# Moving three pieces of work inside the prefix of a hybrid SSD/gMLP trunk: the split of h, the squares of x, the exponential of dt

### What does this kernel compute?

```python
h = rmsnorm(x, norm1_g[l]) * (1 + sc1) + sh1
proj = h @ w_in
z, xbc, dt_raw, gm = jnp.split(proj, ...)
xbc = jax.nn.silu(causal_dwconv(xbc, conv_w, conv_b))          # 4 taps
dt = jax.nn.softplus(dt_raw + dt_bias)
a = -jnp.exp(a_log)
a_cs = jnp.cumsum(dt * a, axis=-1)
decay_st = jnp.exp(a_cs[..., -1:] - a_cs)
states = jnp.einsum("bclgn,bclgrp->bcgrpn", bc, xc * decay_st[..., None])
```

### Which lines change?

GpSimd does `split_h(r)` ahead of `reduce(r + 1)` in its loop. ScalarE's `squares_x(r + 2)` moves to i = 6 of every prefix tile but the last (it was at i = 1, in tile 0 at i = 4). ScalarE's `dt_exp_of(r)` moves from i = 1 to i = 0, except in tile 0, where it stays at i = 1. No work is added or removed.

```diff
             low_w(3)
             for r in range(1, R + 1):
                 norm_h(r)
+                split_h(r)
                 if r < R:
                     reduce(r + 1)
-                split_h(r)
...
                 if q:
                     silu(q - 1)
+                if i == (0 if r else 1):
+                    dt_exp_of(r)
                 if r < R:
-                    if i == 1:
-                        dt_exp_of(r)
                     if q == 2:
                         high_w(3)
                     if q == 4:
-                        squares_x(2)
                         high_w(4)
                     at = i - (5 if r == 0 else 2)
                     if 0 <= at < 4:
                         high_h(r + 1, (2 * at, 2 * at + 1))
-                    if i == 1 and 0 < r < R - 1:
+                    if i == 6 and r < R - 1:
                         squares_x(r + 2)
                     if i == DECAY_AT[r]:
                         act.wait_ge(dec_mm, r + 1)
...
                 else:
                     if i == 1:
-                        dt_exp_of(r)
                         high_s(1)
```

### Where does the old version spend its time?

One profiled execution on the slowest core, in us unless ns is written; L12 is line 12 of the kernel. 1 busy time (PEld: TensorE's weight loads), 2 busy tenths in 40 slices (PEclk: granted clock), 3 DMA queues, 4 the chain that ended last, 5 costly groups with the idle time before them and its releaser, 6 DMA issues.

```text
span 807.5 us, 16265 instructions; the slowest of 8 cores (797.9 to 807.5 us)
## 1 busy us (share of the span) xinstructions
PE 730.8 (91%) x5449; PEld 675.7 (84%) x5449; DVE 556.7 (69%) x1131; ACT 401.2 (50%) x623; POOL 222.9 (28%) x221
## 2 busy tenths in 40 slices
PE   3796898989898999989999999989997999999992
PEld 1355787979797988989989797979997999999992
DVE  2566867878786478877766876497887766665443
ACT  3236638374656546374474532453655554544440
POOL 0024645171625244233252486550000000000000
PEclk9898799999999999989999999999999999999996
DMA  8953131514030330315220324624541645546522
GB/s 235 331 175 106 54 109 50 164 47 131 28 99 8 92 121 31 127 54 185 78 79 28 104 106 126 202 92 158 191 176 65 243 164 201 169 140 174 184 73 53
DMA packets 23168, 99.98 MB, mean 124 GB/s; under 512 B 1968, under 2 KB 11440, under 8 KB 13744
## 3 DMA queue, kind: packets, MB, share of 16 engines
q1 hardware_dynamic: 23088, 98.95, 37.7%
HBM read 97.89 MB, written 1.06 MB: 123 GB/s over the span
## 4 chain that ended last, share of the span: by engine, by line
PE 72%; DVE 12%; issue 8%; ACT 4%; DMA 1%; DVEq 1%; POOL 0%; ACTq 0%; SPq 0%; POOLq 0%
PE banks L1476 53%; PE banks L1637 2%; PE bank L1476 2%; PE banks L1611 2%; PE banks L1563 2%; PE bank L1525 2%; DMA ada_raw<-ada_first 1%; DVE acc L1030 1%; ACT L634 1%; DVE dt_p L918 1%; PE banks L1672 1%; PE banks L1695 1%; PE bank L1551 1%; DVE y_lo L1233 1%; DVE dt_b L907 1%
## 5 line engine op out<-in xcount | busy, mean ns | idle before, releaser
L1476 PE MATMUL banks<-h_hi,wx_hi 128*128 128x260 f32 (+1 forms) x640 | 196.3, 307 | 6.6 <-DVE wx_lo L1016 6.6
L1476 PE MATMUL banks<-h_lo,wx_hi 128*128 128x260 f32 (+1 forms) x640 | 186.4, 291 | 0.0
L1476 PE MATMUL banks<-h_hi,wx_lo 128*128 128x260 f32 (+1 forms) x640 | 186.2, 291 | 0.0
L1030 DVE SCALAR_TENSOR_TENSOR acc<-banks,vecs_sb,acc 128x256 f32<-128x256 f32 (+1 forms) x246 | 117.5, 478 | 67.2 <-ACT acc L611 58.3
L1476 PE MATMUL banks<-h_hi,w_hi 128*128 128x258 f32 (+1 forms) x528 | 154.9, 293 | 4.9 <-DVE w_lo L1016 4.3
L1476 PE MATMUL banks<-h_hi,w_lo 128*128 128x258 f32 (+1 forms) x528 | 150.0, 284 | 0.0
L1476 PE MATMUL banks<-h_lo,w_hi 128*128 128x258 f32 (+1 forms) x528 | 149.9, 284 | 0.0
L1476 PEld LDWEIGHTS banks<-h_hi,wx_hi 128*128 128x128 f32 x640 | 126.0, 197 | 10.0 <-issue 9.5
L1476 PEld LDWEIGHTS banks<-h_lo,wx_hi 128*128 128x128 f32 x640 | 126.4, 197 | 2.3 <-issue 2.2
L1476 PEld LDWEIGHTS banks<-h_hi,wx_lo 128*128 128x128 f32 x640 | 126.0, 197 | 0.0
L547 ACT ACTIVATE w_hi<-raw 128x2048 fp32r<-128x2048 f32 (+1 forms) x59 | 103.9, 1760 | 21.6 <-PE banks L1476 17.6
(11 more groups left out here) (309 smaller groups left out, 1490.8 us busy)
## 6 DMA issues: line engine op xcount, KB each, us to landing
raw<-units SPq DMA_DIRECT2D x64, 1024.0 KB, 6.0
raw<-units SPq DMA_DIRECT2D x16, 704.0 KB, 4.9
ada_raw<-ada_first SPq DMA_DIRECT2D x8, 1024.0 KB, 19.2
x_raw<-x_pre SPq DMA_DIRECT2D x7, 1040.0 KB, 9.9
x_raw<-x_own SPq DMA_DIRECT2D x1, 1048.0 KB, 7.6
x<-x_own SPq DMA_DIRECT2D x1, 1032.0 KB, 12.8
out<-x SPq DMA_DIRECT2D x4, 258.0 KB, 5.5
wsT<-ws_t SPq DMA_DIRECT2D x1, 512.0 KB, 4.9
```

The costliest lines, as they stand in the source:

```text
L1030: ins = V.scalar_tensor_tensor(out=a[:, 0:t], in0=bank[q % 3][:, lo:lo + t], scalar=vec("cw", 12 * (2 - back) + j), in1=a[:, 0:t], op0=ALU ...
L1476: ins = T.matmul(out, w, a, start=first and n == 0, stop=last and n == 2)
```

### How long did it take before?

| | |
|---|---|
| time, median of 3 runs | 808.64 us (808.44 to 857.69) |
| profiled execution: time, span | 808.86 us, 807.5 us |
| PE busy | 730.8 us, 91% |
| DVE busy | 556.7 us, 69% |
| ACT busy | 401.2 us, 50% |
| POOL busy | 222.9 us, 28% |
| mean granted clock of TensorE, slowest core | 0.962 |
| prefix, tiles 0 to 6 | about 60 to 338 us of the span |

### Did it help?

The edit cost 2.0% of the run time.

The changed kernel took 825.71 us (median of 6 runs, 820.55 to 874.19), the kernel before 808.54 us beside it (6 runs); the ratio is 1.0195, 95% interval 1.0163 to 1.0228. So it is slower, by about 2%, where 811 us was forecast. In some executions two cores or more show a lower mean clock than the others (mostly 0.92 to 0.93, at times 0.80 to 0.90, where the others have 0.95 to 0.97) and take longer, so the medians are of all executions, the ratios leave the slowest of them out, and for the experiments the spans of the other, undisturbed, cores are given beside. The profiled executions took 808.86 us before and 822.13 us after, 13.3 us apart.

What follows compares the result with a forecast made beforehand. TensorE was taken to bound the prefix. From 808.6 us, less 16 gained, plus 12.5 for statistics waits and 8 for tile 0, came 813, lowered to 811 for VectorE's catching up; range 799 to 820.

Steps and rivals of the forecast that it cites:

- VectorE would fall less behind, worth 16 us: Prefix tiles: earlier exponential and sums off the dt chain save 2.5 us in tiles 1-5, 3.5 in 6, 7, start of 0.
- TensorE would wait at the statistics, 2.5 us in each of five tiles: Statistics matmul: squares behind tile 6's tap delay GpSimd's sums, so TensorE waits for them, 12.5 us in all.
- The start of the sums: Tile 3: GpSimd's sums start after output tile 6's tap (0.5 us), SiLU (0.4) and squares (1.9).
- The way to a faster kernel that the prediction named: GpSimd slows VectorE's chain more than counted, 4.5 us per tile return, sums run unhindered: about 797 us; over 2% faster 0.05.
- Tile 0 would wait nearly 10 us, 8 of them new: Tile 0: sums stand behind the whole split; TensorE waits nearly 10 us, 1.5 replacing its present split wait.
- The stall lets VectorE catch up, hence 811 and not 813: Prefix tiles: TensorE's stall gives VectorE time to catch up, so the summed 813 us was lowered to 811.
- the first term: The 16 us gain from VectorE falling less behind with taps and dt chain in the prefix tiles.

### Why was the prediction wrong?

The main cause of the measured outcome: the sums of squares, which GpSimd makes for the next tile but one, now come so late that TensorE, which works in order, stands at the statistics matmul for 26.8 us in five of six prefix tiles, and each of these waits is followed by matmuls at half clock. When GpSimd's sums were made half as long (four of the eight squares left out, every instruction else kept in its place), the wait fell to 9.7 us and the median span of the eight cores from 817.6 to 792.1 us. When TensorE took the statistics one output tile later, the wait fell to 11.3 us and the median span of the cores whose clock was not lowered ("undisturbed" below) to 800.3. Two steps of the prediction failed: the cost of the slower clock stood in it at nothing, and the waits at the statistics were too short in it, since the sums take longer at their new place.

- *VectorE would fall less behind, worth 16 us.* Borne out: TensorE's waits for VectorE's weighted tokens (xdec) and for dt times a (da) fell from 22.3 to 6.9 us on the same core, 15.4 us. The stall did not buy this: with the statistics one output tile later, most of the stall was gone and these waits stayed at 7.1 us. The earlier exponential by itself, on the kernel before, gave about 7 us of time (0.9919 of the time before) with only 3.7 us less of these waits.
- *TensorE would wait at the statistics, 2.5 us in each of five tiles.* Right in mechanism, mis-sized. The start of the sums was forecast well: 2.8 us after the tap of the seventh output tile, by measurement from 239.76 to 242.60. Their length was not: 4.8 us were taken from a place where VectorE had taps and 32-column dt steps beside them, and at the new place they took 5.6 to 6.6 us beside VectorE's adasum (its 1024-column running sum for the modulation) in four tiles. The waits were 3.4 to 4.4 us in four tiles and none in the fifth, where TensorE has 3.3 us of other products ahead of the statistics and the sums took 4.8: 16.6 us in place of 12.5. The way to a faster kernel that the prediction named had the sums run unhindered; it was the reverse.
- *Tile 0 would wait nearly 10 us, 8 of them new.* Right: 10.2 us, and with tile 0 put back as before the undisturbed cores were 9 us quicker.
- *The clock after a wait.* This term was missing from the sum. The rows of the kernel before already had it: its 24 matmuls at 99.56 took 5.21 us where 2.9 is usual. Behind the waits of tiles 0 and 3 the granted clock was 0.50, which is 1.2 of 2.4 GHz, and in all five tiles the 24 matmuls behind the wait took 3.9 to 4.9 us: 7.8 us in all, and 0.4 to 0.6 more in each pair of statistics matmuls (0.96 to 1.21 us where 0.60 is usual). TensorE had stood idle 3.4 to 10.2 us ahead of each. The kernel before had slow stretches of its own, so the net is smaller: counting half of TensorE's busy time in the stretches of granted clock 0.50, the clock cost 18.6 us before and 25.8 after (medians of the eight cores), 7.2 more. Successive matmuls of 260 columns start 0.21 to 0.22 us apart behind the wait of tile 3, and 0.12 apart at full clock. The Trainium skill, "TensorE: Matmul & The Clock Gate", section "Wait — 56ns, not 53.3ns?", has back-to-back matmuls start N ÷ 1.2 GHz apart while the array is cold. For 260 columns an estimate by it is 217 ns, and the trace agrees.
- *The stall lets VectorE catch up, hence 811 and not 813.* Not borne out. VectorE's relief was already in the first term, it did not hang on the stall, and the idle time lost the clock besides.

By terms: TensorE's idle time went from 48.8 to 57.0 us (medians of the eight cores; the new waits less those that went), 8.2 more, and the clock's cost rose by 7.2. Together that is 15.4 us, against 13.6 us of longer span, so the two account for the whole loss and come out 2 us too high. Put into the forecast, the longer waits (about 5 us) would have made 816 of 811 and the clock (about 7) 818, both inside the stated range of 799 to 820; with both it is 823, against 822.1 us in the profiled execution and a median of 825.7 over all six.

Why the two halves of the move cannot be judged singly: with only the squares back at their old place TensorE still waited 24.8 us for the sums (median core 817.6 us), since the sums stood behind the split; with only GpSimd's order back it waited 19.9 us for the sums and 13.1 for the split (median undisturbed core 822.0). In tiles 1, 2, 3 and 5 of the changed kernel squares and split end within 0.2 us of each other, so taking away either one moves nothing there; in tile 0 it is mostly the order that holds the sums back (10.2 us of wait, 3.7 with the order put back).

Why the sums grew: they grew in the four tiles in which adasum runs beside them, and adasum went from 1.28 us to 1.98 and 1.83 beside the sums of tile 3 and 2.33 beside those of tile 2, while VectorE's taps, which read one input from PSUM, took 0.48 us on average in both kernels. The Trainium skill, "GPSIMD Engine Reference", section 8, "Key points", says that GpSimd shares its SBUF interfaces with VectorE, with contention against VectorE instructions that have two SBUF inputs or a two-port mode. The traces fit it, as adasum reads two SBUF tensors. That the port is the cause was not isolated by a run.

What stays open: no run moved adasum away from the sums, so how much of the loss its overlap makes was not measured, and no run tells when a wait is followed by the slower clock and when not (see the last section).

### What carries over to other kernels?

When work on a helper engine is moved away from a chain that it slows, follow its result to the in-order engine that takes it: here the move freed 15 us of waiting for VectorE and made 27 us of waiting for GpSimd. Take the length of the moved work from a place where the neighbour engine does what it will do at the new place, and count the slow matmuls behind each TensorE wait of some microseconds, here about 2 us each. Try the edits of a change one by one: the exponential alone gave 0.8% (median core 797.2 us, against 804.0 before). With all three edits and the statistics one output tile later the undisturbed cores took 800.3 us, so even there the moved sums and squares bought nothing over the exponential alone.

### What did the runs show of the hardware that was not expected?

- GpSimd's sums and VectorE's adasum slow each other: four passes took 4.7 to 4.8 us without it, 5.6 to 6.6 with it; adasum 1.28 us by itself, up to 2.33 beside the sums (tile 2 of the changed kernel, at 196.79).
- With the exponential alone moved, VectorE's 32-column steps took 0.17 to 0.19 us in some places and 1.2 inside GpSimd's passes (1.23 at 205.02, 1.18 at 208.32), longer than a tap of 256 columns that reads PSUM, 0.48 beside the same passes.
- The cost behind a wait was not in proportion to it: behind 3.4 us (tile 1) 24 matmuls took 4.17 us, behind 10.2 us (tile 0) 4.54, behind 4.4 us (tile 5) 4.88. With the statistics one output tile later, the clock stayed at 1.00 behind tile 2's wait of 1.3 us, but behind tile 3's, also 1.3 us, it fell to 0.50 from 237.7 to 241.2.
